# Five hand-overs reordered, and the window attention's normalisation shared between ScalarE and VectorE

## The chip, the cores and the metric

The kernel runs on one core of a Trainium2 chip. The core has a matrix engine (PE, TensorE), a vector engine (DVE, VectorE), a scalar engine (ACT, ScalarE), GpSimd (POOL) and SyncE (SP, which here starts the weight loads). Each engine runs its own list of instructions in order and waits on semaphores for the others. The metric is the device time of one execution in microseconds; lower is better. A difference under 0.2% (7.3 us) is about what a measurement of this kernel can't tell from no change.

## What is computed

The reference runs two blocks of two layers each, one after the other, all in float32. Width is 1024, there are 512 tokens and 256 context tokens. Layer 0 of the first block is a differential attention (each head has two softmaxes, the second subtracted with a learned weight), layer 1 a neighbourhood attention; each is followed by a squared-relu MLP, and both take shift, scale and gate from modulation vectors. Each layer of the second block projects its input once, and feeds a retention branch and a window-attention branch from it; a gated sum of the two goes through a product, and then comes an MLP. Cut to what the change touches:

```python
def diff_attend(q, k, v, lam):                       # block 1, layer 0
    s = jnp.einsum('bqhmd,bkhmd->bhmqk', q, k) * ATTN_SCALE
    p = jax.nn.softmax(s, axis=-1)
    w = p[:, :, 0] - lam * p[:, :, 1]
    return jnp.einsum('bhqk,bkhe->bqhe', w, v)

def rotate(x, pos, theta, rot_dim):                  # retention q and k, window q and k
    x1, x2 = xf[..., :half], xf[..., half:rot_dim]
    out = jnp.concatenate([x1 * cos - x2 * sin, x2 * cos + x1 * sin, xf[..., rot_dim:]], axis=-1)

def attention_branch(q, k, v, sink, pad):            # block 2, window attention
    q, k = rotate(q, ...), rotate(k, ...)
    ...
    p = softmax(concatenate([s_sink, s_meta, s_band], axis=-1))
    o = (einsum(p[..., 1:1 + N_META], meta_v) + einsum(p[..., 1 + N_META:], vband))

def squared_relu_mlp(h, w1, w2):
    return jnp.square(jax.nn.relu(h @ w1)) @ w2
```

## The kernel before

Each engine has its program, written out by hand: `tensor_program`, `scalar_program`, `vector_program`, `pool_program` and `sync_program`. A weight tile is loaded by SP into `weight_raw` (three of them in turn), ACT copies it rounded to `weight_hi` (L1427), DVE takes the rest as `weight_lo` (L2053), and PE makes each product as three passes, high by high, low by high and high by low (L666, L697, L738). Activations are split in the same way (`h_hi` by ACT, `h_lo` by DVE at L2503 where they come from the attention).

Attention runs in units, and between the steps of a unit a "fill" puts pieces of products that are to be made anyway, so that PE has work while DVE and ACT make the softmax. A `Fill` has a budget in microseconds that it spends as it is called; all engines run the same planner with the same numbers, so that their orders fit. In the differential attention (`units(g, fill, tail)`, four groups g) `sweep` runs the units, and the last unit of a group is finished by the next group's first one as its `tail`: `scale_out` (DVE L2450 scales the result rows, PE L1033 transposes them) and `turn_out` (ACT L1642). Group 3's fills are the output product, whose input splits are L1688 on ACT and L2503 on DVE, and at its start a piece of the modulation of later layers (mod, DVE L2219).

The MLP of layer 0 (`mlp`) starts with products in PSUM banks that ACT evacuates with relu into `scratch` (L1726), DVE squares (L2547) and ACT copies as `hidden_hi` (L1730). `vector_rows` (Silu over a row tile, L1547) stands between the layer's attention and this MLP on ACT; its result is needed later, for the modulation.

In the second block `hybrid_layer` first makes the q and k of retention group 0 with products whose banks ACT evacuates: for each of q and k and each half of the tokens one scaled copy (L1803) and four copies of 32 partitions (L1808), which swap neighbouring groups of partitions; POOL (L3190) and DVE (L2635, L2639) then make the rotation out of both. ACT follows with `chunk_rates`, `query_decay` and `decay_strip` (L1781 to L1774, Exp), and then with `squares(1)` (L1465), whose squares POOL sums (L2999) for the root mean square that PE reduces (L754). The retention goes on when `ret_turn` (PE L1177) turns `ret_k`.

The window attention of layer 0 has 20 units, that of layer 1 has 16; a unit is two heads by one block of queries. `sweep_ahead` runs them: for unit i it makes score(i+2), expo(i+1), turn_weights(i), norm(i+1), a fill, turn_out(i-1) and values(i). On PE the score is L1332, the turned weights L1345 and the values L1360. DVE adds the mask and takes the maximum (L2870 to L2877) in score, and in norm the reciprocals of the two sums (L2885) and one multiplication for each of the two heads (L2890). ACT makes the exponentials (L1916), copies the turned weights (L1927) and the result (L1935). Some fills hold the projection of the next heads' q (`win_project`): ACT copies the product's bank as `win_q` (L1887), and PE rotates it at once with a permutation matrix (L1147).

## Time and profile before

| | us |
|---|---|
| median of 3 executions | 3670.24 |
| lowest, highest | 3669.53, 3672.28 |
| the profiled execution | 3672.32 |
| its span, first to last instruction | 3670.5 |
| PE busy | 3549.3 (97%) |
| DVE busy | 1850.3 (50%) |
| ACT busy | 1401.3 (38%) |
| POOL busy | 477.9 (13%) |

PE is busy for nearly all of the span, so what is read is the 121 us in which it isn't, and the stretches in which the clock granted to it was at half. The other engines' idle time matters only where PE waits for them. The column PEclk of a windows view is the mean granted clock as a share of full speed.

### The profile page before, as it was taken

What the parts mean: (1) busy time and instruction counts of PE and PEld (TensorE: products, weight loads), DVE (VectorE), ACT (ScalarE), POOL (GpSimd) and SP (SyncE); (2) the same over time, 40 slices, a digit from 0 to 9 for tenths busy, and PEclk for the clock granted to TensorE, in tenths of its full rate; (3) what the DMA queues carried; (4) which work ended last, traced back from release to release, by engine and by line L of the source; (5) the groups of instructions that cost most, each with busy time, mean ns of one, the idle gap of its engine ahead of it and who ended that gap; (6) DMA issues with size and microseconds to landing.
All of it is one profiled execution on the core that took longest, in us unless ns stands there. A gap on an engine that the chain in (4) does not pass through costs nothing.

```text
span 3670.5 us, 59228 instructions
## 1 busy us (share of the span) xinstructions
PE 3549.3 (97%) x24474; PEld 3151.7 (86%) x24474; DVE 1850.3 (50%) x3320; ACT 1401.3 (38%) x2777; POOL 477.9 (13%) x586
## 2 busy tenths in 40 slices
PE   7999999999999999999999999999998999999998
PEld 7888778888888887888899899999997977888887
DVE  4555556565545556544455664443344566444444
ACT  3455444122124444422343452442234335234232
POOL 1222211000012342100011100110003110011001
PEclk9999999999999999999999999999998999999999
DMA  5111221333322111232322113222221111322232
GB/s 195 64 60 62 71 79 66 130 121 120 121 93 73 58 57 57 86 95 96 97 77 63 48 56 93 90 81 87 93 88 52 53 58 54 95 94 92 92 98 75
DMA packets 88250, 306.43 MB, mean 83 GB/s; under 512 B 10016, under 2 KB 13216, under 8 KB 87728
## 3 DMA queue, kind: packets, MB, share of 16 engines
q1 hardware_dynamic: 85184, 293.25, 24.5%
q0 software_dynamic: 2800, 9.41, 0.8%
q8 instruction: 195, 3.19, 0.4%
q14 instruction: 71, 0.58, 0.1%
HBM read 300.52 MB, written 2.10 MB: 82 GB/s over the span
## 4 chain that ended last, share of the span: by engine, by line
PE 90%; DVE 5%; ACT 3%; POOL 1%; issue 1%; DMA 0%; SPq 0%; POOLq 0%; DVEq 0%; ACTq 0%
PE bank L666 66%; PE bank L738 6%; PE bank L697 2%; PE bank L1025 1%; PE bank L984 1%; PE bank L927 1%; PE bank L1053 1%; PE bank L1078 1%; DVE weight_lo L2053 1%; PE bank L1332 1%; PE bank L1360 1%; PE bank L1065 1%; PE bank L1345 1%; PE bank L1013 1%; PE bank L1226 1%
## 5 line engine op out<-in xcount | busy, mean ns | idle before, releaser
L2053 DVE TENSOR_TENSOR weight_lo<-weight_raw,weight_hi 128x1024 fp32r<-128x1024 f32 (+1 forms) x464 | 558.3, 1206 | 507.2 <-ACT weight_hi L1427 506.7
L1427 ACT ACTIVATE weight_hi<-weight_raw 128x1024 fp32r<-128x1024 f32 (+1 forms) x464 | 477.0, 1032 | 640.5 <-PE bank L666 370.1
L666 PE MATMUL bank<-h_hi,weight_hi 128*128 128x512 f32 (+1 forms) x1288 | 468.7, 364 | 17.8 <-DVE h_lo L2503 9.1
L666 PE MATMUL bank<-h_hi,weight_lo 128*128 128x512 f32 (+1 forms) x1288 | 453.5, 352 | 0.0
L666 PE MATMUL bank<-h_lo,weight_hi 128*128 128x512 f32 (+1 forms) x1288 | 453.5, 352 | 0.0
L666 PE MATMUL bank<-u_hi,weight_hi 128*128 128x272 f32 (+2 forms) x1392 | 431.0, 310 | 2.4 <-DVE weight_lo L2053 1.5
L666 PE MATMUL bank<-u_lo,weight_hi 128*128 128x272 f32 (+2 forms) x1392 | 422.8, 304 | 0.0
L666 PE MATMUL bank<-u_hi,weight_lo 128*128 128x272 f32 (+2 forms) x1392 | 421.8, 303 | 0.0
L2999 POOL TENSOR_TENSOR scratch<-scratch 128x256 f32<-128x256 f32 (+2 forms) x132 | 111.9, 852 | 2038.7 <-ACT scratch L1465 2034.8
L666 PEld LDWEIGHTS bank<-h_hi,weight_hi 128*128 128x128 f32 x1288 | 246.6, 191 | 68.9 <-issue 28.6
L666 PEld LDWEIGHTS bank<-u_hi,weight_hi 128*128 128x128 f32 x1392 | 264.1, 190 | 17.4 <-issue 4.5
L666 PE MATMUL bank<-hidden_hi,weight_hi 128*128 128x512 f32 (+1 forms) x792 | 276.5, 349 | 0.1
L666 PE MATMUL bank<-hidden_lo,weight_hi 128*128 128x512 f32 (+1 forms) x792 | 276.2, 349 | 0.0
L666 PE MATMUL bank<-hidden_hi,weight_lo 128*128 128x512 f32 (+1 forms) x792 | 275.9, 348 | 0.0
L666 PEld LDWEIGHTS bank<-h_hi,weight_lo 128*128 128x128 f32 x1288 | 246.0, 191 | 33.0
L666 PEld LDWEIGHTS bank<-u_lo,weight_hi 128*128 128x128 f32 x1392 | 263.9, 190 | 9.7 <-issue 1.0
L666 PEld LDWEIGHTS bank<-u_hi,weight_lo 128*128 128x128 f32 x1392 | 263.8, 190 | 9.7
L666 PEld LDWEIGHTS bank<-h_lo,weight_hi 128*128 128x128 f32 x1288 | 246.8, 192 | 28.7
L1726 ACT ACTIVATE scratch<-bank 128x512 f32<-128x512 f32 (+1 forms) x198 | 93.9, 481 | 319.5 <-PE bank L666 315.2
L2547 DVE TENSOR_TENSOR scratch<-scratch 128x512 f32<-128x512 f32 (+2 forms) x128 | 97.5, 761 | 216.8 <-ACT scratch L1726 216.8
L2330 DVE SCALAR_TENSOR_TENSOR residual<-bank,mod,residual 128x512 f32<-128x512 f32 (+1 forms) x155 | 95.6, 627 | 159.7 <-PE bank L666 159.6
L666 PEld LDWEIGHTS bank<-hidden_hi,weight_hi 128*128 128x128 f32 x792 | 149.9, 189 | 20.4 <-issue 0.9
(336 smaller groups left out, 7902.0 us busy)
## 6 DMA issues: line engine op xcount, KB each, us to landing
weight_raw<-in_w_mlp SPq DMA_DIRECT2D x128, 512.0 KB, 3.7
weight_raw<-in_w_ff SPq DMA_DIRECT2D x128, 512.0 KB, 3.7
weight_raw<-in_w_in SPq DMA_DIRECT2D x92, 512.0 KB, 3.7
weight_raw<-in_w_mod SPq DMA_DIRECT2D x80, 512.0 KB, 4.6
weight_raw<-in_a_w_qkv SPq DMA_DIRECT2D x24, 512.0 KB, 4.7
weight_raw<-in_b_w_qkv SPq DMA_DIRECT2D x24, 512.0 KB, 3.7
first_weight<-in_w_mod SPq DMA_DIRECT2D x16, 512.0 KB, 15.3
weight_raw<-in_w_ret_o SPq DMA_DIRECT2D x16, 512.0 KB, 3.9
```

The costliest lines, as they stand in the source:

```text
L666: m = e.matmul(view[:, 0:hi - lo], a[:, k, :], b[:, k0 + k, lo:hi], start=(k == 0 and i == 0), stop=(k == kt - 1 and i == 2))
L697: m = e.matmul(views[job][:, 0:hi - lo], a[:, k, :], b[:, k, lo:hi], start=(k == 0 and i == 0), stop=(k == KT - 1 and i == 2))
L738: m = e.matmul(view[:, to:to + 2 * P], b[:, k, lo:lo + P], a[k // 4][:, k % 4, :], start=(k == 0 and i == 0), stop=(k == KT - 1 and i == 2))
L927: m = e.matmul(stat[hh][0:n, c:c + 2], sq[:, lo:lo + n], pair_ones, start=True, stop=True)
L984: return e.matmul(view[:, 0:c - a], QK[b][r, hh, P * qt:P * qt + P], QK[b][r, 2 + hh, a:c], start=True, stop=True)
L1013: m = e.transpose(view[:, P * (k - kts[0]):P * (k - kts[0]) + P], SCR[:, 2 + i % 2, P * k:P * k + P], ident)
L1427: e.activation(whi[s % N_SPLIT][:, 0:kt, :], raw[n % N_RAW][:, 0:kt, :], ACT.Copy).then_inc(*tick("act_split", ("hi", n)))
L1726: e.activation(SCR[:, j, lo:hi], view_of(*job)[:, 0:hi - lo], ACT.Relu).then_inc(*tick("act_mlp", ("relu", name, q, m), ("free", *job)))
L2053: e.tensor_tensor(wlo[s][:, 0:kt, :], raw[n % N_RAW][:, 0:kt, :], whi[s][:, 0:kt, :].bitcast(F32), ALU.subtract).then_inc(*tick("dve_split ...
L2330: e.scalar_tensor_tensor(out=x_all(k, b)[:, a:b], in0=view_of(*job, span)[:, 0:b - a], scalar=mod(layer, v, k, stream(a)), in1=x_all(k, b) ...
L2547: e.tensor_tensor(SCR[:, 2 + j, a:n], SCR[:, j, a:n], SCR[:, j, a:n], ALU.mult).then_inc(*tick("dve_mlp", ("msq", name, q, m)))
L2999: e.tensor_tensor(SCR[:, 5, lo:hi], SCR[:, 5, lo:hi], SCR[:, square_row(norm, k), lo:hi], ALU.add).then_inc(*tick("pool_norm", ("sum", nor ...
```

## The change

Six places are edited.

1. `sweep_ahead` calls `fill(2.0)` once more ahead of its first fill, so that later fills of the window attention lie elsewhere.
2. In the differential attention's group 3, ACT and DVE make the first five splits of the output product's input before the tail's `turn_out`, and DVE makes the tail's `scale_out` before the group's first score.
3. In layer 1 of the second block, group 0, q and k are rotated by PE with a permutation matrix (`rotate`, four matmuls) instead of ACT's 16 copies at L1808; the bank is free after the first copy.
4. `vector_rows` moves from before MLP 0 to after the copy of its second hidden tile.
5. `squares(1)` moves ahead of `chunk_rates`, `query_decay` and `decay_strip`.
6. In the window attention ACT normalises head 0 of a unit (a Copy with the reciprocal as its scale, which waits for DVE's reciprocal), and DVE head 1 alone.

The diff, cut to its core:

```diff
@@ sweep_ahead @@
     expo(0)
     norm(0)
+    fill(2.0)
     fill()
...
+def with_splits(tail, splits):
+    scale_out, turn_out = tail
+
+    def split_then_turn():
+        run(itertools.islice(splits, 5))
+        turn_out()
+    return scale_out, split_then_turn
...
@@ ScalarE and VectorE, group 3 of the differential attention @@
-                    fill = Fill((3 - layer) * n + 1 + layer, out + cost, splits(), itertools.islice(side, 1),
+                    out, heads_split = KT * product_cost(q_tokens(layer), 6), iter(splits())
+                    if layer == 0:
+                        tail = with_splits(tail, heads_split)
+                    fill = Fill((3 - layer) * n + 1 + layer, out + cost, heads_split, itertools.islice(side, 1),
...
@@ TensorE, ret_project @@
+                        if (layer, g, part) == (1, 0, 0):
+                            for kind, dst in ((0, RQ), (1, RK)):
+                                rotate(("rrot", layer, g, kind), dst[:, b, :], perm_xpos,
+                                       at("rx", layer, g, kind), HYBRID)
...
@@ ScalarE, mlp, and diffusion_layer @@
+                        if (name, q, m) == (("mlp", 0), 0, 1):
+                            vector_rows()
...
                 attention_layer(layer, side1)
-                if layer == 0:
-                    vector_rows()
...
@@ ScalarE, retention @@
                             e.activation(dst[:, b, lo:hi], view_of(*job)[:, 0:hi - lo], ACT.Copy, scale=sc).then_inc(
-                                *tick("act_proj", ("rx", layer, g, kind)))
+                                *tick("act_proj", ("rx", layer, g, kind), ("free", *job)))
+                            if (layer, g) == (1, 0):
+                                return
...
                     if g == 0:
+                        squares(1)
                         chunk_rates()
                         query_decay(0)
                         decay_strip(0)
                         decay_strip(1)
-                        squares(1)
...
@@ ScalarE, window attention @@
-                sweep_ahead(len(units), (score, expo, turn_weights, nothing, nothing, turn_out), fill)
+                def norm(i):
+                    _, nq, ts, _ = geometry(units[i][1])
+                    x = WS[i % 3][0][0:nq, 1:17 + P * len(ts)]
+                    e.wait_ge(*at("rc", 2, layer, i))
+                    e.activation(x, x, ACT.Copy, scale=w_small(i, 4, nq)).then_inc(
+                        *tick("act_attn", ("n", 2, layer, i, 0)))
+
+                sweep_ahead(len(units), (score, expo, turn_weights, norm, nothing, turn_out), fill)
...
@@ VectorE, diff_units @@
+                if g == 3:
+                    tail[0]()
+                    tail = (nothing, tail[1])
...
@@ VectorE, retention @@
+                                if (layer, g) == (1, 0):
+                                    rotate(dst[:, b, :], ("rrot", layer, g, kind), tab(1), kind,
+                                           at("rr", layer, g - 1, kind), at("rx2", layer, g, kind),
+                                           ("rr", layer, g, kind), HYBRID)
+                                    continue
...
@@ VectorE, window attention @@
-                    for s in range(2):
-                        x = WS[i % 3][s][0:nq, 1:17 + P * len(ts)]
-                        e.tensor_scalar(x, x, w_small(i, 4 + s, nq), None, ALU.mult).then_inc(
-                            *tick("dve_attn", ("n", 2, layer, i, s)))
+                    x = WS[i % 3][1][0:nq, 1:17 + P * len(ts)]
+                    e.tensor_scalar(x, x, w_small(i, 5, nq), None, ALU.mult).then_inc(
+                        *tick("dve_attn", ("n", 2, layer, i, 1)))
```

**ACT at the start of MLP 0.** Before, the table load and the Silu of L1547 stand ahead of the first evacuation of a bank:

```order
L1427 ACTIVATE weight_hi_53<-weight_raw_49 128x1024
L1547 ACT_TABLE_LOAD
L1547 ACTIVATE vector_rows<-vector_rows 128x2048
L1726 ACTIVATE scratch<-bank 128x512
L1726 ACTIVATE scratch<-bank 128x256
L1730 ACTIVATE hidden_hi<-scratch 128x768
L1726 ACTIVATE scratch<-bank 128x512
L1726 ACTIVATE scratch<-bank 128x256
L1730 ACTIVATE hidden_hi<-scratch 128x768
L1427 ACTIVATE weight_hi_54<-weight_raw_51 128x1024
```

Now they stand behind the second `hidden_hi` (L1563 is the line's number in the changed kernel, L1742 and L1746 are L1726 and L1730 of before):

```order
L1443 ACTIVATE weight_hi_53<-weight_raw_49 128x1024
L1742 ACTIVATE scratch<-bank 128x512
L1742 ACTIVATE scratch<-bank 128x256
L1746 ACTIVATE hidden_hi<-scratch 128x768
L1742 ACTIVATE scratch<-bank 128x512
L1742 ACTIVATE scratch<-bank 128x256
L1746 ACTIVATE hidden_hi<-scratch 128x768
L1563 ACT_TABLE_LOAD
L1563 ACTIVATE vector_rows<-vector_rows 128x2048
L1443 ACTIVATE weight_hi_54<-weight_raw_51 128x1024
```

They moved behind two evacuations and two copies, and still stand ahead of `weight_hi_54`, the weight tile of a later product.

**ACT at the start of the second block's layer 1**, where retention q and k leave their banks. Before:

```order
L1803 ACTIVATE ret_q<-bank 128x272
L1808 ACTIVATE hybrid_tmp<-bank 32x272 x4
L1803 ACTIVATE ret_q<-bank 128x256
L1808 ACTIVATE hybrid_tmp<-bank 32x256 x4
L1803 ACTIVATE ret_k<-bank 128x272
L1808 ACTIVATE hybrid_tmp<-bank 32x272 x4
L1803 ACTIVATE ret_k<-bank 128x256
L1808 ACTIVATE hybrid_tmp<-bank 32x256 x4
L1781 ACT_TABLE_LOAD
L1781 ACTIVATE chunk_rates<-chunk_rates 128x8
L1784 ACTIVATE chunk_rates<-log_decay,hybrid_tables 128x8 x2
L1784 ACTIVATE chunk_rates<-log_decay,hybrid_tables 16x8
```

Now (L1819 is L1803, L1481 is L1465, L1797 is L1781):

```order
L1819 ACTIVATE ret_q<-bank 128x272
L1819 ACTIVATE ret_q<-bank 128x256
L1819 ACTIVATE ret_k<-bank 128x272
L1819 ACTIVATE ret_k<-bank 128x256
L1481 ACTIVATE scratch<-residual 128x256 x8
L1797 ACT_TABLE_LOAD
L1797 ACTIVATE chunk_rates<-chunk_rates 128x8
L1800 ACTIVATE chunk_rates<-log_decay,hybrid_tables 128x8 x2
```

The 16 copies of 32 partitions are gone, and the eight squares stand ahead of the table load and the rates.

**The first rotation within layer 1's window attention, on PE.** Before, it stands behind unit 1's turned weights, and the fill behind unit 0's is twelve passes of a product (two of the twelve and what follows them are shown):

```order
L666 MATMUL bank<-u_lo,weight_hi_54 128x512
L666 MATMUL bank<-u_hi,weight_lo_57 128x512
L1360 MATMUL bank<-scratch,win_v 64x128 x6
L1332 MATMUL bank<-win_k,win_q 128x16 x2
L1332 MATMUL bank<-win_k,win_q 128x256 x2
L1345 MATMUL bank<-shape_constants,scratch 128x128 x8
L1147 MATMUL bank<-win_q,hybrid_tables 128x512
L666 MATMUL bank<-u_hi,weight_hi_52 128x512
```

Now the added fill has been spent ahead of the units, and the rotation stands behind unit 0's turned weights (L1361 is L1345, L1159 is L1147, L678 is L666):

```order
L1348 MATMUL bank<-win_k,win_q 128x16 x2
L1348 MATMUL bank<-win_k,win_q 128x384 x2
L1361 MATMUL bank<-shape_constants,scratch 128x128 x6
L1159 MATMUL bank<-win_q,hybrid_tables 128x512
L678 MATMUL bank<-u_hi,weight_hi_52 128x512
L678 MATMUL bank<-u_lo,weight_hi_52 128x512
L678 MATMUL bank<-u_hi,weight_lo_55 128x512
```

**ACT at the same place.** Before (L1927 is the turned weights' copy, L1887 the copy that the rotation waits for):

```order
L1916 ACTIVATE scratch,small<-scratch,small 128x401 x2
L1927 ACTIVATE scratch<-bank 128x512 x2
L1887 ACTIVATE win_q<-bank 128x512
L1427 ACTIVATE weight_hi_54<-weight_raw_50 128x1024
L1935 ACTIVATE window_out_T<-bank 128x128
```

Now (L1934 is L1916, L1945 is L1927, L1960 is the new normalisation, L1905 is L1887, L1443 is L1427, L1953 is L1935):

```order
L1934 ACTIVATE scratch,small<-scratch,small 128x401 x2
L1945 ACTIVATE scratch<-bank 128x384 x2
L1960 ACTIVATE scratch<-scratch,small 128x400
L1905 ACTIVATE win_q<-bank 128x512
L1443 ACTIVATE weight_hi_54<-weight_raw_50 128x1024
L1934 ACTIVATE scratch,small<-scratch,small 128x401 x2
L1945 ACTIVATE scratch<-bank 128x512 x2
L1960 ACTIVATE scratch<-scratch,small 128x400
L1953 ACTIVATE window_out_T<-bank 128x128
```

The normalisation has come between the turned weights' copy and the copy of `win_q`, and in units without a projection between the turned weights' copy and that of the result. The same holds at the two other rotations of layer 1 (behind units 3 and 6) and at the three of layer 0 (behind units 0, 4 and 7).

## Rows read from the trace of the kernel before

**Rows 1.** The page: busy us of each engine, share of span, instructions.

```profile
PE 3549.3 (97%) x24474; PEld 3151.7 (86%) x24474; DVE 1850.3 (50%) x3320; ACT 1401.3 (38%) x2777; POOL 477.9 (13%) x586
```

**Rows 2.** PE's waits: waited for, us in total, times, longest us.

```profile
PE bank L754 <- POOL scratch L2999: 7.2, 1, 7.2
PE bank L666 <- ACT scratch L1726: 6.5, 4, 4.1
PE bank L1147 <- ACT win_q L1887: 6.2, 8, 1.3
...
PE bank L1177 <- DVE ret_k L2639: 4.0, 1, 4.0
...
PE bank L666 <- DVE mod L2219: 3.5, 1, 3.5
```

**Rows 3.** Windows: busy us (instructions), PEclk the granted clock, DMA share, GB/s.

```profile
443.30:453.50 10.20, 6.68 (x25) 4.76 (x22) 9.10 (x16) 7.97 (x17) 0.00 (x0) 0.50 0.44 141
546.80:552.80 6.00, 5.97 (x15) 4.69 (x16) 2.38 (x3) 1.65 (x2) 0.64 (x1) 0.52 0.62 227
604.00:607.00 3.00, 3.00 (x9) 2.32 (x8) 2.09 (x3) 1.60 (x3) 0.00 (x0) 0.50 0.00 0
1477.70:1485.70 8.00, 7.97 (x55) 8.00 (x56) 4.99 (x10) 3.93 (x8) 3.29 (x5) 0.80 0.22 68
2808.70:2825.80 17.10, 6.79 (x32) 6.16 (x33) 9.87 (x24) 6.38 (x14) 5.88 (x8) 0.50 0.09 32
2995.00:3088.00 93.00, 87.53 (x642) 63.42 (x641) 66.51 (x167) 55.47 (x133) 8.80 (x29) 1.00 0.12 38
```

**Rows 4.** Timeline of PE: start us, us, what, idle before with its releaser.

```profile
546.83 0.76 PE L666 MATMUL bank<-h_hi,weight_hi 128*128 128x512 f32 x1 [3.14 <-DVE h_lo L2503]
```

**Rows 5.** The same for a shorter wait, in block 1's layer 1.

```profile
1477.72 0.55 PE L666 MATMUL bank<-h_hi,weight_hi 128*128 128x256 f32 x1 [2.20 <-DVE h_lo L2503]
```

**Rows 6.** Timeline of DVE, start of differential attention group 3.

```profile
442.88 0.96 DVE L2053 TENSOR_TENSOR weight_lo<-weight_raw,weight_hi 128x768 fp32r<-128x768 f32 x1 [1.55 <-ACT weight_hi L1427]
443.75 5.29 DVE L2503 TENSOR_TENSOR h_lo<-attn_out_T,h_hi 128x768 fp32r<-128x768 f32 x6
```

**Rows 7.** Timeline of ACT, start of MLP 0.

```profile
601.02 1.91 ACT L1547 ACTIVATE vector_rows<-vector_rows 128x2048 f32<-128x2048 f32 x1
...
619.39 1.06 ACT L1427 ACTIVATE weight_hi<-weight_raw 128x1024 fp32r<-128x1024 f32 x1 [2.00 <-DMA weight_raw<-in_w_mlp]
```

**Rows 8.** Timeline of ACT, start of layer 1's retention.

```profile
2798.59 1.59 ACT L1808 ACTIVATE hybrid_tmp<-bank 32x272 f32<-32x272 f32 x4
...
2806.18 1.28 ACT L1781 ACT_TABLE_LOAD   x1
...
2809.15 1.01 ACT L1465 ACTIVATE scratch<-residual 128x256 f32<-128x256 f32 x3
```

**Rows 9.** Timeline of DVE, the same place.

```profile
2815.55 1.23 DVE L2053 TENSOR_TENSOR weight_lo<-weight_raw,weight_hi 128x1024 fp32r<-128x1024 f32 x1 [18.51 <-ACT weight_hi L1427]
```

**Rows 10.** Timeline of POOL, the same place.

```profile
2809.93 5.06 POOL L2999 TENSOR_TENSOR scratch<-scratch 128x256 f32<-128x256 f32 x6 [3.92 <-ACT scratch L1465]
```

**Rows 11.** Timeline of PE, the same place.

```profile
2820.87 0.90 PE L1177 MATMUL bank<-shape_constants,ret_k 128*128 128x128 f32 x3 [3.96 <-DVE ret_k L2639]
```

**Rows 12.** Timeline of ACT at the second rotation within layer 1's window attention.

```profile
3024.80 0.87 ACT L1927 ACTIVATE scratch<-bank 128x384 f32<-128x384 f32 x2 [2.75 <-PE bank L1345]
3025.56 0.60 ACT L1887 ACTIVATE win_q<-bank 128x512 f32<-128x512 f32 x1
```

**Rows 13.** Timeline of DVE at the same rotation.

```profile
3026.55 0.15 DVE L2885 RECIPROCAL small<-small 128x2 f32<-128x2 f32 x1
```

**Rows 14.** Timeline of PE at the same rotation.

```profile
3026.21 1.12 PE L1147 MATMUL bank<-win_q,hybrid_tables 128*128 128x512 f32 x2 [1.18 <-ACT win_q L1887]
```

**Rows 15.** Timeline of PE, a bank that comes free late.

```profile
3061.98 1.14 PE L1332 MATMUL bank<-win_k,win_q 64*128 64x16 f32 x8 [0.58 <-ACT window_out_T L1935]
```

**Rows 16.** ACT's longer exponentials in 2995:3088: busy us, mean ns, idle before.

```profile
L1916 ACT ACTIVATE scratch<-scratch,small 128x401 f32<-128x401 f32 x16 | 10.0, 632 | 2.4 <-DVE small L2877 2.3
```

1 line of the change is left out of this document (removed).

## The prediction

> **What bounds the kernel now.** I read the page's table of engines first. PE is busy for 3549.3 of 3670.5 us [rows 1], so the kernel is bound by PE, and an edit can gain only out of the 121 us in which PE stands, or out of stretches in which its clock is low. Second I read PE's waits, grouped by what ends them [rows 2]. Three of the rows there are places that the change touches: 7.2 us for POOL's sums of squares and 4.0 us for `ret_k` at the start of layer 1's retention, 4.1 us (the longest of four) for the first evacuated bank of MLP 0, and 3.5 us for the modulation at the start of group 3. A fourth row tells of a place that the change may harm: eight rotations of `win_q` that wait for ACT's copy, 6.2 us together. Third I read windows with their granted clock [rows 3]. In 93 us of layer 1's window attention PE is busy for 87.53, DVE for 66.51 and ACT for 55.47. Neither DVE nor ACT is full, so moving busy time from one to the other gives nothing by itself; what counts is which of them PE waits for next.
>
> **Start of group 3 (edit 2).** DVE waits 1.55 us for `weight_hi`, then makes the weight's low part in 0.96 us, six low splits in 5.29 [rows 6], and the modulation behind them, and PE's product starts just behind that, after 3.5 us [rows 2]. Now the splits of five of the six can start before the weight is there, and only the wait of 1.55 us goes from this chain, since the 6.3 us of work stay in it. DVE's earlier `scale_out` lets PE transpose the tail sooner, but this product waits for the splits. I take 1.4 of the 1.55. The bounds are 0 and 3.5, the whole wait. Sum: -1.4.
>
> **Start of MLP 0 (edit 4).** The Silu is 1.91 us behind a table load of 1.28 us (the same load as at 2806.18 in [rows 8]), together 3.2, and PE waits 4.1 for the bank behind them. That wait falls to about 1. But the pair still stands ahead of a weight's high part (`weight_hi_54`, in the order above), and ACT is the chain here up to the wait for a weight load at 619.39 [rows 7]: the instructions of ACT and DVE are the same, in another order. So 3.2 us are only moved: PE waits about 1.0, then about 2.0 for that weight, then about 2.6 instead of its short waits, and the sixth product starts at about 621.8, as before. Sum: 0, bounds -3.3 (all of it stays saved) and +0.3.
>
> **Start of layer 1's retention (edits 3 and 5).** Of the 16 copies, four take 1.59 us [rows 8], so the 16 take 6.3 us. In the order of before, ACT does them, then the table load at 2806.18 and the rates, then the squares from 2809.15; DVE's first instruction behind all this is the weight's low part at 2815.55 [rows 9], and PE's turn of `ret_k` starts 5.3 us after that, at 2820.87 [rows 11]. In the new order ACT copies q and k until about 2799.9, makes the squares while POOL sums them at 0.84 us each (six in 5.06 [rows 10]), so that it is free at about 2806.5, and then has table load and rates, 3.05 us, to 2809.5. The weight's high part ends at 2810.5, its low part at 2811.8, centring takes 1.4, and the rotation 2 x 1.6 now that DVE reads the rotated half from a bank: 2816.4 instead of 2820.87. PE's four matmuls lie in its slack. Sum: -4.5. The bounds are -5.0 (rotation on DVE as cheap as before) and -3.9 (the banks come late).
>
> **Window attention (edits 1 and 6): the rotations.** At the rotation of [rows 12 to 14], PE ended the turned weights at T = 3026.21 - 1.18 = 3025.03. ACT copied them and then `win_q`, and PE went on at T + 1.18. DVE's reciprocal ended at T + 1.67, since it stands behind the next score's mask and maximum. Now ACT waits for that reciprocal ahead of `win_q`. The new instruction isn't in this trace. The nearest row is Exp over 401 columns, 632 ns [rows 16], also ACT from SBUF to SBUF with one operand for each partition; I take 0.62, and 0.52 for the units of 272 columns, with bounds of 0.4 and 0.8. Then comes the copy of 0.60. So PE goes on at T + 2.9. Behind a score of 256 columns the reciprocal comes at T + 0.93, and PE goes on at T + 2.1. Layer 1 has rotations straight behind the turned weights of units 0, 3 and 6: waits of 2.9, 2.8 and 2.1 instead of 3.65 in all, +4.1. In layer 0 they stand behind units 0, 4 and 7; the first and last have some product passes ahead of them. Waits of 1.6, 3.1 and 0.7 instead of three of 0.47 make +4.0. The extra `fill(2.0)` takes product passes away from just these places.
>
> **Window attention: the banks.** Behind a fill of only six passes, ACT's result copy, which frees the bank of the next score, now stands behind the normalisation. Such waits are there already, the longest of layer 1 0.58 us [rows 15]. With about ten short fills and 0.3 each I take +3, bounds 0 and +6. The first unit's wait of 0.4 goes with the fill, and the ends of both stages come to +0.8 by one table load more in layer 0's end and a product less in layer 1's. Sum for the window attention without the clock: 4.1 + 4.0 + 3.0 - 0.4 + 0.8 = +11.5.
>
> **What speaks against edit 6 in the notes.** The windows row shows DVE with 66.51 of 93 us busy, so idle for over a quarter [rows 3]. The Trainium skill, in "Perfetto Trace Analysis", section "Optimizing Scalar/DVE Operations", says that some work of DVE may be given to ScalarE if DVE is saturated; by that rule this edit has no reason to gain, which the row above says too. The table load is 1.28 us in [rows 8], and the timeline has the next instruction of ACT right behind it. The Trainium skill, in "ScalarE: Activation LUTs", section "What ACT_TABLE_LOAD costs", adds a drain of some 1.38 us to each; by that the edit of MLP 0 would move 4.6 us instead of 3.2, and my sum for it would still be 0.
>
> **The clock.** Each wait of PE of 2.2 us or more in this trace that I looked at is followed by a stretch at half clock. After 3.14 us [rows 4] the 6 us behind it are granted 0.52, which costs some 2.9 us; after 2.20 us [rows 5] the 8 us behind it are at 0.80, which costs 8 x 0.20 = 1.6. After waits of 1.2 us in the window attention the clock stays at full [rows 3]. Three of the new waits are of 2.8 us or more. At 1.6 each, the smaller of the two prices, they cost 3 x 1.6 = +4.8. The bounds are 0 (none) and 4 x 2.9 = +11.6.
>
> **The sum.** -1.4 + 0 - 4.5 + 11.5 + 4.8 = +10.4 us. The profiled execution took 3672.3, so it would take 3682.7; the median of three is 2.1 lower, and I put the forecast at 3670.24 + 10.4 = 3680.6, about 3681.
>
> **The rivals.** (a) The waits grow, but the clock doesn't fall within the window attention, since PE is busy on both sides of each: +5.6, 3676. For it speaks that three of the four stretches that follow a long wait come where several waits stand close together; against it the wait of 2.20 us. (b) The clock decides, on the other side: the stretches at half speed of the edited places come back. At 443.3 PE's 6.68 us of work at 0.50 would be 3.3 shorter, at 604 its 3.0 us 1.5 shorter, at 2808.7 its 6.79 us 3.4 shorter [rows 3], together -8.2. Without a fall at the rotations: -5.9 - 8.2 + 11.5 = -2.6, 3667.6; if the bank waits and the ends (3.8) are nothing too, 3664, and if the Silu's 3.3 stay saved as well, 3660.5. It needs waits under some 2 us at the edited places, and two of the three still have more by my times. (c) The edit of normalisation makes ACT the engine that PE waits for in nearly every unit: 36 units by 0.5 us instead of ten by 0.3, +18 in place of +3, 3696. Against it: ACT has 37 idle us in the 93 [rows 3], and needs about 9 more. (d) The Silu's move stays a gain, -3.3 alone: 3677.
>
> **Chances.** Forecast (3678 to 3687) 0.42; (a) 0.22; (d) 0.06; (b) 0.20, about half of it under 3663; (c) or larger clock losses 0.10. A measurement of this kernel tells 0.2%, 7.3 us, from no change, so slower means over 3677.6: the forecast and (c), 0.50 with the little of (a) and (d) that lies above, less the little of the forecast that lies below. Faster means under 3662.9: 0.12. The rest, 0.38, is no change that can be told. The range from 3664 to 3690 leaves out the lower part of (b) and the upper of (c).
>
> **What would show it.** In the changed kernel's profile: PE's wait for `win_q` at 13 to 14 us in place of 6.2, with single waits near 3; the wait for POOL's squares under 3 us and PE's turn of `ret_k` 4 to 5 us sooner against the product before it; in MLP 0 three waits of 1 to 3 us in place of one of 4.1, and its sixth product at the same distance from the MLP's start; in group 3 a wait of about 2 us for the modulation; and a granted clock under 1.00 in windows behind the rotations. I am wrong if the waits for `win_q` stay near 6 us, which would mean that the reciprocal isn't late, or if the clock stays at 1.00 behind waits of 2.8 us.

## The result

Six executions of the changed kernel have a median of 3685.09 us (3681.53 to 3686.72), six of the kernel before 3671.42 us (3669.53 to 3672.58). The ratio is 1.0037 with an interval of 1.0027 to 1.0047, so the change makes the kernel slower by 13.7 us. The profiled execution has a span of 3682.0 us against 3670.5, 11.5 us more.

The page of the changed kernel, each engine's busy time, beside [rows 1]:

```profile
PE 3552.8 (96%) x24482; PEld 3151.3 (86%) x24482; DVE 1839.6 (50%) x3286; ACT 1413.7 (38%) x2799; POOL 477.2 (13%) x586
```

PE's busy time grew by 3.5 us and the span by 11.5, so most of the loss is PE standing. PE's waits, grouped as in [rows 2] (waited for, us in all, times, longest). In the changed kernel L1159 is L1147 of before, L1905 the copy of `win_q`, L1348 the score and L1953 the copy of the window attention's result:

```profile
PE bank L1159 <- ACT win_q L1905: 13.7, 8, 2.9
...
PE bank L1348 <- ACT window_out_T L1953: 7.4, 6, 3.1
...
PE bank L678 <- DVE weight_lo L2078: 5.9, 6, 2.7
...
PE bank L678 <- DVE mod L2244: 3.9, 1, 3.9
...
PE bank L678 <- ACT scratch L1742: 3.4, 4, 1.0
...
PE bank L766 <- DVE ret_v L2644: 2.2, 1, 2.2
...
PE bank L1193 <- DVE ret_k L2624: 1.2, 1, 1.2
```

The rotations of `win_q` wait for 13.7 us instead of 6.2, and the scores for a bank 7.4 us instead of 1.6, and once more 1.38 us (at 3069.82), which the view puts down to issue. The wait of 7.2 us for POOL's sums is gone; 2.2 for `ret_v` and 1.2 for `ret_k` are left at that place. Of MLP 0's wait of 4.1 us 1.0 is left, and `weight_lo` has taken more.

The table below sets the same events of PE against each other. Each is the end of a wait that both traces have, but for the sixth product of MLP 0, for which PE doesn't wait before. It shows in which stretch the 11.5 us came about.

| stretch | before, us | after, us | difference |
|---|---|---|---|
| start of the span to the last weight wait before group 3 | 401.54 | 403.47 | +1.93 |
| group 3 of the differential attention | 145.29 | 143.91 | -1.38 |
| to the sixth product of MLP 0 | 75.03 | 75.41 | +0.38 |
| to the window attention of layer 0 | 1441.33 | 1438.82 | -2.51 |
| window attention of layer 0 and what follows | 315.57 | 328.56 | +12.99 |
| to the retention of layer 1 | 414.85 | 413.34 | -1.51 |
| start of layer 1's retention, to the turn of `ret_k` | 27.26 | 22.05 | -5.21 |
| retention, to the window attention of layer 1 | 174.82 | 174.57 | -0.25 |
| window attention of layer 1 | 105.62 | 112.63 | +7.01 |
| to the last wait, 13 us from the end | 556.25 | 556.31 | +0.06 |

The three places of the hand-overs give 6.2 us. The two window attentions take 20.0. The first, fourth and sixth rows, -2.1 in all, are stretches in which nothing was changed. There the granted clock falls at other places in the two executions, and only one execution of each is compared.

This is the second rotation within the changed kernel's window attention of layer 1, to be read against [rows 12 to 14]. Timelines of PE, of ACT and of DVE (start, duration, instruction, idle before and its releaser):

```profile
3028.99 0.88 PE L1361 MATMUL bank<-shape_constants,scratch 128*128 128x128 f32 x6
3032.64 0.70 PE L1159 MATMUL bank<-win_q,hybrid_tables 128*128 128x512 f32 x1 [2.77 <-ACT win_q L1905]
```

```profile
3029.64 0.87 ACT L1945 ACTIVATE scratch<-bank 128x384 f32<-128x384 f32 x2 [2.79 <-PE bank L1361]
3031.58 0.52 ACT L1960 ACTIVATE scratch<-scratch,small 128x272 f32<-128x272 f32 x1 [1.07 <-DVE small L2918]
3032.01 0.58 ACT L1905 ACTIVATE win_q<-bank 128x512 f32<-128x512 f32 x1
```

```profile
3030.44 1.04 DVE L2910 TENSOR_REDUCE small<-scratch 128x1 f32<-128x401 f32 x2
3031.39 0.15 DVE L2918 RECIPROCAL small<-small 128x2 f32<-128x2 f32 x1
```

PE's turned weights end at 3029.87. ACT has copied them by 3030.51 and waits 1.07 us for DVE's reciprocal (L2918), which stands behind two reductions of the next score. Then comes the normalisation, 0.52 us, and only then the copy of `win_q` that PE waits for. PE stands for 2.77 us where it stood for 1.18.

Timelines of PE and ACT at the longest wait for a bank, in layer 0, beside [rows 15]:

```profile
2146.31 0.41 PE L1376 MATMUL bank<-scratch,win_v 128*64 128x16 f32 x8
2149.78 1.22 PE L1348 MATMUL bank<-win_k,win_q 64*128 64x16 f32 x8 [3.06 <-ACT window_out_T L1953]
```

```profile
2146.05 0.52 ACT L1960 ACTIVATE scratch<-scratch,small 128x272 f32<-128x272 f32 x1 [1.70 <-DVE small L2918]
2146.48 1.04 ACT L1443 ACTIVATE weight_hi<-weight_raw 128x1024 fp32r<-128x1024 f32 x1
2147.53 1.28 ACT L1851 ACT_TABLE_LOAD   x1
2148.83 0.73 ACT L1851 ACTIVATE hybrid_tmp<-hybrid_tmp 128x272 f32<-128x272 f32 x2
2149.47 0.26 ACT L1953 ACTIVATE window_out_T<-bank 128x128 f32<-128x128 f32 x1
```

The copy of the result at 2149.47 frees the bank. Ahead of it ACT has waited 1.70 us for the reciprocal, and then has the normalisation of 0.52 us, which are both new, and a weight's high part, a table load and the gate of the retention (L1851), which lie in the fill.

Windows of the changed kernel behind three of the new waits (columns as in [rows 3], the granted clock is the third number from the end):

```profile
2131.00:2141.00 10.00, 8.86 (x72) 8.01 (x73) 4.61 (x19) 6.97 (x20) 0.73 (x4) 0.83 0.17 55
2149.00:2165.00 16.00, 15.22 (x133) 13.37 (x135) 10.31 (x29) 12.25 (x29) 0.35 (x2) 0.89 0.17 50
3012.00:3025.00 13.00, 11.85 (x79) 8.64 (x80) 7.08 (x19) 7.24 (x17) 2.34 (x7) 0.87 0.14 42
```

At full clock these would be 1.00, as in 93 us of layer 1's window attention of before [rows 3]; in layer 0's it doesn't fall before either. 10 x 0.17 + 16 x 0.11 + 13 x 0.13 = 5.2 us are lost there.

### The profile page after: what moved, and what is told of

It reads as the page before. It is cut to its first block and busy times, and to the rows that moved or that the text cites. A ratio compares the mean times of both kernels' runs of the same rounds, so it can differ in the third digit from the quotient of the medians.

```text
span 3682.0 us, 59229 instructions
## 1 busy us (share of the span) xinstructions
PE 3552.8 (96%) x24482; PEld 3151.3 (86%) x24482; DVE 1839.6 (50%) x3286; ACT 1413.7 (38%) x2799; POOL 477.2 (13%) x586
## 5 line engine op out<-in xcount | busy, mean ns | idle before, releaser
L1443 ACT ACTIVATE weight_hi<-weight_raw 128x1024 fp32r<-128x1024 f32 (+1 forms) x464 | 476.9, 1031 | 638.1 <-PE bank L678 376.4
L678 PE MATMUL bank<-h_hi,weight_hi 128*128 128x512 f32 (+1 forms) x1288 | 468.5, 364 | 19.7 <-DVE h_lo L2531 9.1
L678 PE MATMUL bank<-h_lo,weight_hi 128*128 128x512 f32 (+1 forms) x1288 | 453.0, 352 | 0.0
L678 PE MATMUL bank<-h_hi,weight_lo 128*128 128x512 f32 (+1 forms) x1288 | 452.3, 351 | 0.0
L678 PE MATMUL bank<-u_hi,weight_hi 128*128 128x272 f32 (+2 forms) x1392 | 430.7, 309 | 1.5 <-ACT scratch L1742 0.8
L678 PE MATMUL bank<-u_lo,weight_hi 128*128 128x272 f32 (+2 forms) x1392 | 422.8, 304 | 0.0
L678 PE MATMUL bank<-u_hi,weight_lo 128*128 128x272 f32 (+2 forms) x1392 | 421.7, 303 | 0.0
L678 PEld LDWEIGHTS bank<-h_hi,weight_hi 128*128 128x128 f32 x1288 | 245.6, 191 | 70.8 <-issue 31.5
L678 PEld LDWEIGHTS bank<-u_hi,weight_hi 128*128 128x128 f32 x1392 | 263.7, 189 | 16.7 <-issue 3.7
L678 PE MATMUL bank<-hidden_hi,weight_hi 128*128 128x512 f32 (+1 forms) x792 | 276.4, 349 | 0.3 <-DVE hidden_lo L2578 0.3
L678 PE MATMUL bank<-hidden_lo,weight_hi 128*128 128x512 f32 (+1 forms) x792 | 276.2, 349 | 0.0
L678 PE MATMUL bank<-hidden_hi,weight_lo 128*128 128x512 f32 (+1 forms) x792 | 275.9, 348 | 0.0
L678 PEld LDWEIGHTS bank<-h_hi,weight_lo 128*128 128x128 f32 x1288 | 245.5, 191 | 33.1
L678 PEld LDWEIGHTS bank<-u_hi,weight_lo 128*128 128x128 f32 x1392 | 263.7, 189 | 9.8
L678 PEld LDWEIGHTS bank<-u_lo,weight_hi 128*128 128x128 f32 x1392 | 263.4, 189 | 9.8 <-issue 1.0
L678 PEld LDWEIGHTS bank<-h_lo,weight_hi 128*128 128x128 f32 x1288 | 246.1, 191 | 28.7
L1742 ACT ACTIVATE scratch<-bank 128x512 f32<-128x512 f32 (+1 forms) x198 | 93.6, 481 | 318.3 <-PE bank L678 312.9
L678 PEld LDWEIGHTS bank<-hidden_hi,weight_hi 128*128 128x128 f32 x792 | 149.9, 189 | 20.3 <-issue 1.0
```

The costliest lines, as they stand in the source:

```text
L678: m = e.matmul(view[:, 0:hi - lo], a[:, k, :], b[:, k0 + k, lo:hi], start=(k == 0 and i == 0), stop=(k == kt - 1 and i == 2))
L1443: e.activation(whi[s % N_SPLIT][:, 0:kt, :], raw[n % N_RAW][:, 0:kt, :], ACT.Copy).then_inc(*tick("act_split", ("hi", n)))
L1742: e.activation(SCR[:, j, lo:hi], view_of(*job)[:, 0:hi - lo], ACT.Relu).then_inc(*tick("act_mlp", ("relu", name, q, m), ("free", *job)))
```

## The experiments

Every ratio below is against runs of the kernel before on the same chip, with a 95% interval. The experiments are in the order in which they were made.

**The hand-overs alone.** `e1_seams_only` is the changed kernel without its edits of the window attention:

```diff
@@ sweep_ahead @@
-    fill(2.0)
     fill()
@@ ScalarE, window attention @@
-                sweep_ahead(len(units), (score, expo, turn_weights, norm, nothing, turn_out), fill)
+                sweep_ahead(len(units), (score, expo, turn_weights, nothing, nothing, turn_out), fill)
@@ VectorE, window attention @@
-                    x = WS[i % 3][1][0:nq, 1:17 + P * len(ts)]
+                    for s in range(2):
+                        x = WS[i % 3][s][0:nq, 1:17 + P * len(ts)]
...
```

> The changed kernel with the window attention as it was (edits 1 and 6 undone). My theory, by the two traces: group 3 gives 1.4 us, layer 1's retention 5.4, MLP 0 costs 0.3, so this kernel is 6 to 7 us faster than the kernel before, 0.9982 of it, with waits for win_q back at 6.2 us in all. Rival: the loss of 13.7 us is also one of the five hand-overs (the stretches in between, the clock); then it is at or over the time of before.

Measured: 3663.16 us against 3669.13, ratio 0.9983 (0.9975 to 0.9992), 6.0 us faster. Its row for the waits on `win_q`:

```profile
PE bank L1158 <- ACT win_q L1904: 6.2, 8, 1.3
```

That is the 6.2 us of before. The first theory holds: the hand-overs gain 6 us, and the window edits lose 3685.09/3671.42 over 3663.16/3669.13, a factor of 1.0054, or 20 us.

**The shared normalisation alone.** `e2_split_only` is the kernel before with edit 6 and nothing else (the parts of ScalarE and of VectorE for the window attention in the change's diff).

> The kernel before with edit 6 alone (head 0 normalised on ScalarE), and no added fill. My theory: ScalarE waits for the reciprocal ahead of the copies that TensorE waits for, whatever the fills are. Waits for win_q: 7.8 us in layer 1 and some 4.7 in layer 0, with the others 14 in all; bank waits 3 to 6 us more than before; in all 11 to 17 us slower than before, 1.0030 to 1.0046. Rival, the added fill is to blame (it puts the rotations straight behind the turned weights and leaves short fills): then this kernel is within 5 us of before.

Measured: 3692.08 against 3669.13 us, ratio 1.0059 (1.0046 to 1.0071), 22.9 us slower by the medians. PE's waits:

```profile
PE bank L1147 <- ACT win_q L1887: 12.0, 8, 2.9
PE bank L1332 <- ACT window_out_T L1935: 9.5, 7, 2.4
```

The cause is right and the size was too small. The rotations wait for 12.0 us, 2 less than expected, the banks for 9.5, which is 7.9 more than before where 3 to 6 were expected. Together this is 13.7 us. The granted clock falls at five of these waits, each time for about 1.7 us of loss, some 8.4 more. That makes 22.1 of the 22.9 us. So the added fill isn't to blame.

**The added fill alone.** `e3_fill_only` is the kernel before with one line more:

```diff
     norm(0)
+    fill(2.0)
     fill()
```

> The kernel before with edit 1 alone (the added fill of 2.0), VectorE normalising both heads. My theory: the copies of win_q come as early as before, so it costs 0 to 3 us, nearly all of it in waits for banks behind short fills. Rival, the added fill is to blame: 8 us or more slower than before.

Measured: 3672.29 us, ratio 1.0008 (0.9999 to 1.0017), 3.2 us slower, at the upper edge of what was expected. This isn't told from zero, and the rival of 8 us is ruled out. The waits for `win_q` are 6.3 us and those for the result's bank 1.8, nearly as before. With the two window edits made together the loss (20 us) is near that of edit 6 alone (22).

**The same instructions, the normalisation later.** `e4_norm_late` moves ACT's normalisation of unit i+1 in the changed kernel behind the fill and behind the result's copy:

```diff
@@ ScalarE, window attention @@
-                sweep_ahead(len(units), (score, expo, turn_weights, norm, nothing, turn_out), fill)
+                def first_norm(i):
+                    if i == 0:
+                        norm(0)
+
+                def late_norm(i):
+                    if i + 1 < len(units):
+                        norm(i + 1)
+
+                sweep_ahead(len(units), (score, expo, turn_weights, first_norm, late_norm, turn_out), fill)
```

> The changed kernel with ScalarE's normalisation of the next unit's head 0 moved behind the fill and behind the copy of the result (turn_out), with nothing else changed: the same instructions on every engine. My theory: the loss was the place of the normalisation, not its work, so waits for win_q fall from 13.7 to 6 to 7 us, those of L1348 for the result's copy from 7.4 to under 3, and the time to 3664 to 3670, 0.998 to 1.000 of before. Rival: ScalarE's added busy time itself (9 us in each window attention) is what TensorE waits for; then the time stays over 3678.

Measured: 3664.54 us, ratio 0.9989 (0.9980 to 0.9997), 4.6 us faster than before. PE's waits:

```profile
PE bank L1159 <- ACT win_q L1905: 6.3, 8, 1.3
...
PE bank L1348 <- ACT window_out_T L1953: 1.5, 2, 0.8
```

ACT does as much as in the changed kernel, and 18 us are back (1.0037 against 0.9989). The place of the normalisation is the cause, not its work. It gains nothing over both heads on DVE (0.9983 for `e1_seams_only`).

**The reciprocal ahead of the score.** `e5_reciprocal_first` leaves ACT as it is in the changed kernel, and moves DVE's normalisation of unit i+1 ahead of its score of unit i+2:

```diff
@@ VectorE, window attention @@
-                sweep_ahead(len(units), (score, nothing, nothing, norm, nothing, nothing), fill)
+                def norm_then_score(i):
+                    if i > 1:
+                        norm(i - 1)
+                    score(i)
+
+                def other_norms(i):
+                    if i == 0 or i + 1 == len(units):
+                        norm(i)
+
+                sweep_ahead(len(units), (norm_then_score, nothing, nothing, other_norms, nothing, nothing), fill)
```

> The changed kernel with VectorE's normalisation of unit i+1 (reciprocals and head 1) moved ahead of its score of unit i+2; ScalarE keeps head 0 at its place ahead of the copies. My theory: of the time that ScalarE holds back the copy of win_q, about 1.1 us at each rotation is waiting for a reciprocal that stands behind the next score, and about 0.5 is the normalisation itself. So single waits for win_q in layer 1 fall from 2.9 to 1.6 or 1.7, all eight from 13.7 to 8 to 10 us, those for the result's copy from 7.4 to 2 to 5, and the time to 3669 to 3677, 1.000 to 1.002 of before. Rival: ScalarE's work is the cause and not the wait; then the time is over 3680.

Measured: 3668.18 against 3671.25 us, ratio 0.9996 (0.9987 to 1.0005). The waits, and the second rotation in layer 1:

```profile
PE bank L1159 <- ACT win_q L1905: 8.0, 8, 1.7
...
PE bank L1348 <- ACT window_out_T L1953: 3.0, 3, 1.3
```

```profile
3024.95 1.12 PE L1159 MATMUL bank<-win_q,hybrid_tables 128*128 128x512 f32 x2 [1.59 <-ACT win_q L1905]
```

The single wait is 1.59 us, between the 2.77 of the changed kernel and the 1.18 of before. So of the 1.6 us added at this rotation 1.2 were waiting for the reciprocal and 0.4 the normalisation itself. In this profile the clock doesn't fall within the window attentions. The time is 1 us under the range expected.

**The normalisation behind the fill only.** `e7_norm_between` puts it behind the fill, but ahead of the result's copy (norm(i+1), then turn_out(i-1)):

```diff
@@ ScalarE, window attention @@
+                def norm_turn_out(i):
+                    if i + 2 < len(units):
+                        norm(i + 2)
+                    turn_out(i)
...
```

> The changed kernel with ScalarE's normalisation of head 0 behind the fill, but still ahead of the copy of the result that frees a bank. My theory: the waits for win_q are those of before, 6 to 7 us, and the bank waits of L1348 lie between those of the changed kernel (7.4) and of e4_norm_late (1.5), since behind a fill with no copy in it the order is the same as in the changed kernel: 4 to 7.4. Time 3668 to 3678. Rival: the bank waits came from the late rotations; then they are as in e4_norm_late and the time is too.

Measured: 3668.55 us, ratio 0.9993 (0.9984 to 1.0002), within the range. PE's waits for `win_q` are 6.3 us in all, and those for a bank:

```profile
PE bank L1348 <- ACT window_out_T L1953: 3.2, 4, 1.2
```

The rotations are as before. The bank waits are 3.2 us, under the 4 expected and over the 1.5 of `e4_norm_late`. Some waits for the same copy stand in other rows of the view: the one put down to issue (1.38 us in the changed kernel, 1.05 here, 0.54 in `e4_norm_late`), and here 0.95 us of a product at 2092.04. With them the sums are 8.8, 5.2 and 2.0. So of the 6.8 us between the changed kernel and `e4_norm_late` about 3.2 are the normalisation ahead of the copy, and 3.6 go when ACT no longer reaches its fill late.

**The Silu in idle time.** `e6_silu_early` is `e1_seams_only` with `vector_rows` ahead of the last weight split before MLP 0:

```diff
@@ ScalarE, turn @@
+                if norm == ("n2", 0):
+                    vector_rows()
                 if count in splits:
                     split_up_to(number[splits[count]])
@@ ScalarE, mlp @@
-                        if (name, q, m) == (("mlp", 0), 0, 1):
-                            vector_rows()
```

> The kernel e1_seams_only with vector_rows (table load and Silu, 3.2 us) put ahead of the weight tile weight_hi_53, in front of which ScalarE stands idle for 7.5 us before MLP 0. My theory: the two moved instructions of edit 4 were still in the chain of ScalarE and VectorE that ends with the load of the sixth weight tile, so that moving them gave nothing; with them in the idle time the waits of 1.9 and 2.3 us at the third and sixth product fall to under 1 and under 1, the load at 613.7 is started some 3 us sooner, and the kernel is 2 to 4 us faster than e1_seams_only, 0.9972 to 0.9978 of before. Rival: the load or the squares of VectorE set the sixth product; then the third product's wait goes and the sixth's grows by as much, and the time is that of e1_seams_only.

Measured: 3662.42 against 3671.25 us, ratio 0.9975 (0.9965 to 0.9985). The interval reaches over that of `e1_seams_only`, so this has to be read from the traces. First ACT and PE in `e1_seams_only`, where the Silu is placed as in the changed kernel:

```profile
603.18 1.28 ACT L1562 ACT_TABLE_LOAD   x1
604.48 1.92 ACT L1562 ACTIVATE vector_rows<-vector_rows 128x2048 f32<-128x2048 f32 x1
606.30 1.04 ACT L1442 ACTIVATE weight_hi<-weight_raw 128x1024 fp32r<-128x1024 f32 x1
```

```profile
608.74 0.47 PE L677 MATMUL bank<-h_hi,weight_hi 128*128 128x512 f32 x1 [1.90 <-DVE weight_lo L2070]
...
619.63 0.47 PE L677 MATMUL bank<-h_hi,weight_hi 128*128 128x512 f32 x1 [2.33 <-DVE weight_lo L2070]
```

Table load and Silu hold back the weight's high part at 606.30, and by it PE's third product at 608.74 and its sixth at 619.63. Now ACT and PE with the Silu early:

```profile
588.00 1.28 ACT L1564 ACT_TABLE_LOAD   x1
589.30 1.91 ACT L1564 ACTIVATE vector_rows<-vector_rows 128x2048 f32<-128x2048 f32 x1
595.47 1.06 ACT L1442 ACTIVATE weight_hi<-weight_raw 128x1024 fp32r<-128x1024 f32 x1 [4.26 <-PE bank L708]
```

```profile
598.80 0.50 PE L677 MATMUL bank<-h_hi,weight_hi 128*128 128x512 f32 x1 [1.27 <-ACT scratch L1743]
...
617.04 0.47 PE L677 MATMUL bank<-h_hi,weight_hi 128*128 128x512 f32 x1 [1.29 <-DVE weight_lo L2070]
```

ACT has done both by 591.2 and stands idle for 4.26 us more. The wait of 1.90 us is gone and the one of 2.33 is 1.29, where under 1 was expected; the first product of the MLP waits 1.27 instead of 1.00. From a wait in front of MLP 0 that both have (at 566.33 and 566.61) the sixth product is 53.3 us away in the one and 50.4 in the other: 2.9 us saved. The rival would have left this distance as it was.

**The squares back behind the rates.** `e8_squares_back` is `e1_seams_only` with edit 5 undone.

> The kernel e1_seams_only with edit 5 undone: the rotation on TensorE, and squares(1) behind the rates. My theory: the rates and the table load, 3.05 us, stand ahead of the squares, POOL's sums end at about 2812 instead of 2807, so TensorE's reduction (L765) waits for POOL some 3 us more, but ret_k needs only the weight and the banks behind ScalarE, whose total is the same; so TensorE's turn of ret_k starts within 1 us of e1_seams_only. Rival: the order of the squares is half of the gain; then the turn of ret_k starts 2 us later or more.

Measured: one execution with its profile, 3662.18 us. From the last weight wait of the products before (2788.05 and 2789.99), the turn of `ret_k` at 2810.13 is 22.1 us away in `e1_seams_only`, and at 2810.68 it is 20.7 away here. The same distance is 22.1 us in all six other profiles that have edits 3 and 5 both, and 20.7 in the two later ones without edit 5. Theory and rival were both wrong: edit 5 costs 1.4 us. ACT in `e1_seams_only`, then here:

```profile
2793.70 1.04 ACT L1480 ACTIVATE scratch<-residual 128x256 f32<-128x256 f32 x3
2796.66 0.42 ACT L1480 ACTIVATE scratch<-residual 128x256 f32<-128x256 f32 x1 [1.92 <-POOL scratch L3024]
...
2800.63 1.28 ACT L1796 ACT_TABLE_LOAD   x1
...
2803.60 1.04 ACT L1442 ACTIVATE weight_hi<-weight_raw 128x1024 fp32r<-128x1024 f32 x1
```

```profile
2795.79 1.28 ACT L1796 ACT_TABLE_LOAD   x1
...
2800.31 0.42 ACT L1480 ACTIVATE scratch<-residual 128x256 f32<-128x256 f32 x1 [0.54 <-POOL scratch L3024]
...
2804.15 1.04 ACT L1442 ACTIVATE weight_hi<-weight_raw 128x1024 fp32r<-128x1024 f32 x1
```

With the squares first ACT waits 1.92 us for POOL at 2796.66, since POOL makes its half of the two rotations (1.31 us each) ahead of its sums. With table load and rates first, ACT works while POOL does so, and no such wait is left.

**Both put together.** `e10_best` is `e6_silu_early` with edit 5 undone.

> The kernel e6_silu_early with edit 5 undone too (squares behind the rates, as e8_squares_back has them). In that kernel's profile the turn of ret_k came 20.7 us after the last wait of the products before it, in e1_seams_only 22.1. So I expect 1.4 us less than e6_silu_early: 0.9972 of before, 10 us faster, bounds 0.9965 and 0.9980. Rival: the 1.4 us are the clock of one execution, which is low at that place in both; then it is 0.9975 to 0.9980 and the turn of ret_k stands 22 us behind that wait.

Measured: 3659.28 against 3669.81 us, ratio 0.9968 (0.9958 to 0.9979), 10.5 us faster than before. The turn of `ret_k` (2808.11) is 20.7 us behind the wait at 2787.41, as expected.

**The copy of win_q at the end of its product.** `e11_copy_early` changes `e10_best` so that ACT makes the copy with the product's last piece, and not when the next fill begins:

```diff
@@ ScalarE, win_project @@
-                        yield from product_T((w_in, 24 + i), of, evacuate if i < 4 else None)
+                        if i in (1, 2, 3):
+                            split_ahead(number[w_in, 24 + i])
+                            for span, (lo, hi) in enumerate(of.spans):
+                                pieces = list(cost_T(hi - lo))
+                                yield from pieces[:-1]
+                                evacuate(span, lo, hi)
+                                yield pieces[-1]
+                        else:
+                            yield from product_T((w_in, 24 + i), of, evacuate if i < 4 else None)
```

> The kernel e10_best with ScalarE's copy of win_q made at the end of the product's last piece instead of at the start of the next fill (within the window attention, tiles 1 to 3). Theory: the rotation's wait is only the copy's place behind the turned weights, so the six waits of 0.5 to 1.3 us (5.0 together) go, while the copy of the result stands 0.6 us later behind it, which costs 0 to 1.5 us in waits for a bank; 3 to 5 us faster than e10_best. Rival: the copy of the result is what TensorE waits for as soon as anything stands ahead of it, as the changed kernel's waits for banks (7.4 us) suggest; then what the rotations give comes back there and the time is that of e10_best.

Measured: 3652.68 us, ratio 0.9950 (0.9936 to 0.9964), the fastest of all, 17 us faster than the kernel before by the medians.

```profile
PE bank L1158 <- ACT win_q L1904: 2.6, 5, 0.7
...
PE bank L1347 <- ACT window_out_T L1960: 1.6, 3, 0.7
```

The three waits of layer 1, 3.65 us, are gone, and nothing of them comes back in the waits for a bank (1.6 as before). The three of layer 0 stayed at 0.47 each, which I hadn't expected. There ACT already stands idle for 0.71 us until PE has ended the product (at 2073.93), and copies in 0.38 us; its order has no part in that wait. From the last wait ahead of layer 1's units to the first behind them it is 101.27 us (2986.22 to 3087.49) where it was 105.62 in `e10_best` (2983.02 to 3088.64), so the traces show 4.35 us for the edit. The difference of the medians is 6.6; the intervals of the two overlap, and the other 2 us are open.

**The changed kernel once more**, for the clock.

> The changed kernel once more, for a second profile. In the first one the granted clock fell at three places of the two window attentions (2134, 2150 and 3013 us), and stayed full after waits of 2.8 us at 2094 and 3032. If a long wait lowers the clock by a fixed rule, the same three places fall again and the other two don't. If it falls by chance or by the phase of some period, other waits are followed by it, while the waits themselves are the same to 0.1 us.

Measured: one execution with its profile, 3682.66 us. In the two window attentions the waits are the same to 0.02 us at every place. Windows of this second profile:

```profile
2088.00:2094.00 6.00, 3.23 (x13) 2.10 (x10) 3.26 (x9) 3.30 (x10) 1.89 (x6) 0.80 0.01 3
2131.00:2141.00 10.00, 9.98 (x86) 9.00 (x88) 5.57 (x19) 7.01 (x21) 1.03 (x5) 0.83 0.18 55
2149.00:2165.00 16.00, 15.87 (x139) 13.59 (x137) 10.31 (x29) 12.24 (x29) 0.35 (x2) 0.89 0.14 49
3012.00:3025.00 13.00, 12.96 (x83) 9.51 (x84) 7.15 (x19) 7.09 (x18) 2.33 (x7) 0.87 0.12 42
3031.00:3044.00 13.00, 12.47 (x88) 8.88 (x90) 7.76 (x19) 7.61 (x20) 2.17 (x7) 1.00 0.13 42
```

The clock falls again at the three places of the first profile, and at 2088 to 2094, where a wait of 2.77 us ends, too. It stays full behind 3031.53, where the wait is also 2.77 us. So the length of the wait alone doesn't decide, and neither of the two outcomes that were set out came in full: the three places fell again, and one more did.

## Where the prediction was right and where it wasn't

**The direction and the size.** The forecast was 3681 in a range of 3664 to 3690, and slower by 10.4 us. Measured were 13.7 (interval 10 to 17) at 3685. The sum was too small by some 3 us, and its parts can be set against the table of stretches. That it came so near is in part luck: the banks alone were 4.2 us more than forecast, while retention and rotations came out 1.3 us better, and the clock's term fits for a wrong reason.

**Group 3: -1.4 forecast, -1.38 measured.** DVE's weight, six low splits and the modulation still make the chain, and of it only the wait of 1.55 us has gone, as the text had it. The text also expected a wait of about 2 us for `mod`, which was wrong: it is 3.9, since PE comes to the product sooner and waits longer.

**MLP 0: 0 forecast, +0.38 measured over a longer stretch.** The waits were forecast as 1.0, 2.0 and 2.6 and are 1.0, 1.9 and 2.7. The same distance is -0.03 us from that of before in `e1_seams_only`, so the 0.38 isn't told from zero. That Silu and table load remain in the chain was tested by `e6_silu_early`, which took 2.9 us off by moving them out of it.

**Retention: -4.5 forecast, -5.21 measured** (bounds -5.0 and -3.9), and -6.6 with the squares left in their place. Two things were mis-sized to the safe side: ACT's four copies took 1.1 us (2808.07 to 2809.15) where the working had 1.7, and the rotation on DVE 1.4 us each and not 1.6. The squares took 6.9 us, to 2816.04, and not 6.6: the working had ACT go at POOL's pace, but not that ACT waits 1.92 us for a POOL that first has its half of the two rotations to make. It also counted edit 5 as part of the gain, and that edit is a cost of 1.4.

**The rotations: +8.1 forecast.** The waits are 13.7 us against 6.2, +7.5. In layer 1 they were forecast as 2.9, 2.8 and 2.1 and are 2.88, 2.77 and 2.02; in layer 0 as 1.6, 3.1 and 0.7, and are 1.61, 2.77 and 0.47. `e4_norm_late` and `e5_reciprocal_first` show the cause, the wait for a reciprocal that stands behind the next score.

**The banks: +3 forecast, +7.2 measured** (7.4 + 1.38 against 1.6), over the bound of 6. This is the term of the sum that was mis-sized. The step took ten short fills at 0.3 us. There are only seven waits, but four of them are of 1.4 to 3.1 us: where the fill also holds a table load and a gate, all of it stands between the late normalisation and the copy that frees the bank. `e2_split_only` shows the same (9.5 us).

**The clock: +4.8 forecast, 5.2 measured** in the three windows. With 7.5 and 7.2 this is 19.9 of the 20.0 us of the two window attentions. So the terms of +0.8 and -0.4 for their ends and their first unit, +0.4 together, are within what is left, and can't be read one by one.

The amount of the clock's term fits, and that is luck; the rule behind it doesn't hold. The text let every wait of 2.2 us or more be followed by a fall. In the changed kernel a wait of 1.51 us was followed by one (at 2132.14), and the two of 2.77 weren't. In the second profile the first of those two was. Of the three waits that the forecast counted, one had a fall behind it; the other two falls are at waits for a bank. The very wait that gave the text its price [rows 5] stands in the changed kernel too, 2.21 us at 1478.84, and the 8 us behind it are at 1.00.

Rival (a), no fall at all, is out by both profiles of the changed kernel. Of rival (b) the condition came true and the price didn't. The stretches at half clock did shrink at the edited places: from 0.66 to 0.77 over 15 us at group 3 (from 440 before and 438 in `e1_seams_only`), from 0.83 to 1.00 over 10 us at MLP 0 (from 600 and 597), from 0.66 to 0.86 over 25 us at the retention (from 2805 and 2794). That is 8 us less lost to the clock, as (b) had it. But the three stretches of the table are in `e1_seams_only` only 1.40, 0.03 and 5.18 us shorter than before, and the medians 6.0. Each of them ends when DVE or ACT delivers, so what PE got back in clock didn't shorten them.

That the falls in the window attentions come from the waits is shown only so far that the kernels with short waits there have none in these stretches (`e3_fill_only`, `e4_norm_late`, `e5_reciprocal_first`, `e7_norm_between`), the changed kernel three or four and `e2_split_only` five. What decides between two equal waits stays open.

**The chances.** Slower had 0.50 and was right, and 3685 lies in the forecast's own band of 3678 to 3687, which had 0.42. Rival (c), ACT as the engine that PE waits for in nearly every unit, fell: in the 36 units PE has 15 waits of a quarter of a us or more. Rival (d), the Silu's gain, fell with the 0.38 above.

## What to carry to other kernels

The instruction given to an engine with idle time cost nothing here by its work (`e4_norm_late`) and some 20 us by its place. Before work is moved to a second engine, look at what it waits for and at what stands behind it in that engine's order; here a Copy of half a microsecond waited for a reciprocal, and two copies that the matrix engine needed stood behind it. Work that fills a slot should go where the engine is seen to be idle in the trace (ahead of the weight split before MLP 0, behind the result's copy), and a step taken off the first wait of a stage should be followed to the end of the stage's chain.

## What the hardware showed beyond that

The granted clock falls also with no wait in front of it. In the profile of before it is 0.79 over 8 us at 1878 and at 2486 with PE busy for all of the 8, which costs 1.7 us each. A busy PE isn't always one with much to do: ahead of both stand 20 products of a single column each.

```profile
1876.32 2.29 PE L754 MATMUL bank<-shape_constants,scratch 128*128 128x1 f32 x20
2485.78 2.34 PE L754 MATMUL bank<-shape_constants,scratch 128*128 128x1 f32 x20
```

In the profile of the changed kernel the same products stand there and both places are at 1.00, so they alone don't decide it either. Between the profiles of before and of the changed kernel the unchanged stretches differ by 2.1 us, for which such falls at different places are the likely cause; that isn't shown. A gain under 2 us can't be read from two spans. It has to be read from distances between events that stand near each other, which here came out alike to 0.1 us for the same order of instructions (22.1 us in seven profiles at the retention).
